# Sixteen mixing-gate projections moved from the last into the second stage of a hybrid decoder step

## The chip, the cores and the metric

The kernel runs on the 8 cores of one Trainium2 chip. Each core works alone, on its own 256 of the 2048 prompt positions (two tiles of 128, tile c and tile 8 + c for core c) and on one of the 8 sampled sequences of 8 tokens. The metric is the device time of one execution in microseconds, that of the slowest core. The engines are TensorE (PE: matmuls; PEld: its weight loads), VectorE (DVE), ScalarE (ACT), GpSimd (POOL) and SyncE (SP), whose queue issues nearly all transfers between the memory (HBM) and the on-chip memory (SBUF). Matmul results lie in PSUM, in 8 banks of 512 fp32 columns.

## What is computed

One decoder layer with two token mixers side by side, cut to what matters:

```python
h = rms_norm(x, norm_g)
z = h @ w_in          # N_IN = 5280 columns, split into:
q_r, k_r, v_r, g_r, c_q, c_kv, k_pe, g_m, mg_r, mg_m = jnp.split(z, ...)   # mg_r, mg_m: 1024 columns each
ret_o, ret_state = ret_mixer(rope(q_r), rope(k_r) * RET_DK**-0.5, v_r)     # retention, 4 heads of 128
p_ret = (head_rms(ret_o) * silu(g_r)) @ w_br_ret
q = (rms_norm(c_q, q_norm_g) @ w_uq)                                       # latent attention, 8 heads
c_kv = rms_norm(c_kv, kv_norm_g)
mla_o = mla_mixer(q_nope, rope(q_pe), c_kv, rope(k_pe), w_uk, w_uv) * silu(g_m)
p_mla = mla_o @ w_br_mla
merged = jax.nn.sigmoid(mg_r) * p_ret + jax.nn.sigmoid(mg_m) * p_mla
y = x + merged @ w_out                                                     # then the final rms_norm
```

Outputs are y, the new latents, rotary keys and retention states, for the prompt and for the samples; the samples attend to 4096 cached positions that are fetched by a page table.

## The kernel before

Every fp32 product is made of three matmuls of split operands (`three`, lines 101 to 105): each operand has a high part (a rounded copy, made by ScalarE) and a low part (the difference, made by VectorE or GpSimd), and high x high, high x low and low x high are added up in PSUM. So each weight of 128x1024 that comes in costs a high part and a low part before TensorE can use it.

Four functions follow each other, with a barrier of all engines between them, where the semaphores of a stage are also given back (`kit`, line 73):

- `front`: the projections of all 17 tiles of tokens. `units` (line 122) is the order of the projections: for each tile keys (KU), values (VU) and latents (CU), and between them the core's own feature blocks (`own`: queries, c_q, the SiLU gates). The own activations stand transposed in `f_xo`, [128, 8, 264] high and low, 264 being the 256 prompt and 8 sampled tokens. SP walks the same list: behind each unit it may store the split latents of a tile (`store_c`, line 341), and behind the keys of the sampled tile DEC it issues the loads of the second stage (`load_ahead`, line 364). `XO` is a copy of `f_xo` in memory, stored behind (CU, 6). `state_behind` (line 798) finishes the new state on VectorE. GpSimd gathers the cached rows: three gathers of 1 MB behind (CU, 13), the fourth and the rotary rows behind (VU, 14).
- `middle`: retention of the own tiles, the query heads, and the whole attention of the sampled tokens. `STEPS` (line 957) is one list that each engine walks in its own way: an engine executes the part of a step that is its own, in the order of the list. The steps are the masked products (`ra`, `rm`, `ro`), the sampled state (`snew`, `da`, `dm`, `do`), the 8 query heads (`head`: product on TensorE, copy on ScalarE, rotation on VectorE, high part on ScalarE, low part on GpSimd), norms, `turn` (transposing 512 gathered keys), `score`, then softmax and `value`. SP loads the up-projections and stores the sampled state, and then loads the latents of all tiles for the third stage (`e_ct`).
- `attend`: the attention of the prompt. Its SP queue loads, near its end, the first four weights of the last stage into the ring `e_w`, `w_out` (4 MB) into `e_wo`, and `XO` back into `e_xo`.
- `merge`: for each of 8 blocks d of 128 output channels, two gate projections (24 matmuls each, on `e_xo`) and one branch projection (2 x 4 x 3 = 24 matmuls, on the outputs of both mixers), in the order of `LOADS` (line 1921). Its `STEPS` (line 1966) are `split` (ScalarE high, VectorE low part of a weight, two ahead of its use), `gate` (TensorE, then a sigmoid on ScalarE), `branch`, `mix` (VectorE multiplies and adds, ScalarE and VectorE split the sum) and `out` (ScalarE high, VectorE low part of one row block of w_out); behind them `y` (the output product in 3 groups x 2 halves) and `norm`. A weight is loaded into the ring of four when the one four before it has been split.

## Time and profile before

| what | us |
|---|---|
| runs of the kernel | 725.67, 741.97, 744.29 (median 741.97) |
| the profiled execution, its own time | 723.03 |
| its span (slowest core, 4) | 721.2 |
| spans of the 8 cores | 709.8 to 721.2 |
| TensorE busy in the span | 647.1 |
| VectorE, ScalarE, GpSimd busy | 418.3, 305.9, 106.7 |
| first stage, by TensorE | 0 to 337.9 |
| second stage | 347.9 to about 455 |
| third stage | about 456 to 606 |
| last stage | 609.0 to 721.2 |

Spans and windows count from the first instruction of the core shown. The rest of the 723.03 us lies around the span. The chain of work that the page follows back from the last instruction is short in this trace (it holds a few per cent of the span), so the argument goes by the stretches, the groups of instructions and the order of time.

### The profile page before, as it was taken

The page shows a single profiled execution, that of the slowest core. Times are in us where ns is not written, and L with a number is a line of the kernel's source. Part 1 is how long each engine was busy: PE and PEld are TensorE (multiplying, and loading weights), DVE is VectorE, ACT ScalarE, POOL GpSimd, SP SyncE. Part 2 cuts the span into 40 slices and gives each one's busy share as a digit, 9 for nine tenths or more (in the row PEclk, how much of TensorE's full clock was granted, in tenths as well). Part 3 has the DMA queues.
Part 4 walks back from the last instruction along what each step waited for, and adds up shares of the span by engine and source line. Part 5 has one row for each costly group of instructions (what it writes and reads, how often), then busy time and mean ns, then how long its engine had stood idle before and what let it go on. Part 6 is the DMA issues. An engine that isn't in the chain of part 4 may idle for free. (4 is left out here: it accounts for less than half of the span.)

```text
span 721.2 us, 10759 instructions; the slowest of 8 cores (709.8 to 721.2 us)
## 1 busy us (share of the span) xinstructions
PE 647.1 (90%) x3923; PEld 563.9 (78%) x3923; DVE 418.3 (58%) x833; ACT 305.9 (42%) x605; POOL 106.7 (15%) x153
## 2 busy tenths in 40 slices
PE   2988999999999999997597777799999986899995
PEld 2867888988999998873596656687879775899964
DVE  4544566566454443244366786677877785477532
ACT  4522443344333231121342566367665665455411
POOL 0014222212201221411142302200000001000000
PEclk9998999999999999999586798899999998999998
DMA  8772324473324411624307200400000194755000
GB/s 251 224 231 90 111 86 140 141 245 118 113 74 154 126 31 40 215 97 118 112 1 222 86 1 0 121 1 1 1 1 1 39 316 152 237 192 184 28 30 32
DMA packets 43844, 78.66 MB, mean 109 GB/s; under 512 B 7520, under 2 KB 27376, under 8 KB 43152
## 3 DMA queue, kind: packets, MB, share of 16 engines
q1 hardware_dynamic: 43072, 73.25, 32.6%
q0 software_dynamic: 720, 4.72, 1.9%
q8 instruction: 32, 0.52, 0.3%
q14 instruction: 20, 0.16, 0.1%
HBM read 68.08 MB, written 9.87 MB: 108 GB/s over the span
## 5 line engine op out<-in xcount | busy, mean ns | idle before, releaser
L103 PE MATMUL f_bank<-f_w,f_xt 128*128 128x512 f32 (+1 forms) x336 | 124.0, 369 | 14.3 <-DVE f_w L677 14.3
L104 PE MATMUL f_bank<-f_w,f_xt 128*128 128x512 f32 (+1 forms) x336 | 122.0, 363 | 0.0
L105 PE MATMUL f_bank<-f_w,f_xt 128*128 128x512 f32 (+1 forms) x336 | 121.8, 363 | 0.0
L103 PEld LDWEIGHTS f_bank<-f_w,f_xt 128*128 128x128 f32 x336 | 64.2, 191 | 23.6 <-issue 12.7
L105 PEld LDWEIGHTS f_bank<-f_w,f_xt 128*128 128x128 f32 x336 | 64.1, 191 | 9.6
L104 PEld LDWEIGHTS f_bank<-f_w,f_xt 128*128 128x128 f32 x336 | 64.3, 191 | 8.7
L575 ACT ACTIVATE m_kw_hi<-f_kr 128x512 fp32r<-128x512 f32 (+2 forms) x20 | 11.0, 565 | 87.7 <-POOL f_kr L473 87.7
L1737 ACT ACTIVATE t_prob<-t_bank,t_nm 128x512 f32<-128x512 f32 x48 | 32.9, 694 | 26.6 <-DVE t_nm L1793 26.5
L1761 DVE TENSOR_TENSOR t_pt<-t_bank,t_pt 128x512 fp32r<-128x512 f32 x48 | 33.0, 688 | 13.7 <-ACT t_pt L1717 13.1
L731 DVE TENSOR_TENSOR m_kw_lo<-f_kr,m_kw_hi 128x512 fp32r<-128x512 f32 (+1 forms) x16 | 11.1, 691 | 47.7 <-ACT m_kw_hi L575 47.7
L2058 DVE TENSOR_TENSOR y_w_lo<-e_w,y_w_hi 128x1024 fp32r<-128x1024 f32 x23 | 27.4, 1221 | 14.2 <-ACT y_w_hi L2017 14.2
L609 ACT ACTIVATE f_pt<-f_bank 32x128 fp32r<-32x128 f32 x16 | 4.3, 267 | 72.2 <-PE f_bank L930 66.2
L103 PE MATMUL f_bank<-f_xo,f_wb 128*128 128x264 f32 x120 | 34.2, 285 | 0.0
L104 PE MATMUL f_bank<-f_xo,f_wb 128*128 128x264 f32 x120 | 34.1, 284 | 0.0
L103 PE MATMUL y_bank<-e_xo,y_w_hi 128*128 128x264 f32 x120 | 34.1, 284 | 0.0
L104 PE MATMUL y_bank<-e_xo,y_w_hi 128*128 128x264 f32 x120 | 34.0, 284 | 0.0
L105 PE MATMUL f_bank<-f_xo,f_wb 128*128 128x264 f32 x120 | 34.0, 283 | 0.0
L105 PE MATMUL y_bank<-e_xo,y_w_lo 128*128 128x264 f32 x120 | 34.0, 283 | 0.0
L1882 PE MATMUL t_bank<-t_pt,t_v 128*128 128x256 f32 x192 | 31.7, 288 | 1.0 <-ACT t_o L1717 1.0
L1868 PE MATMUL t_bank<-m_ident,t_prob 128*128 128x128 f32 x192 | 29.0, 273 | 3.5 <-ACT t_prob L1737 3.3
L1882 PEld LDWEIGHTS t_bank<-t_pt,t_v 128*128 128x128 f32 x192 | 28.0, 189 | 4.0 <-issue 1.2
L1717 ACT ACTIVATE t_pt<-t_bank 128x512 fp32r<-128x512 f32 x48 | 28.8, 601 | 3.6 <-PE t_bank L1868 3.0
(410 smaller groups left out, 1766.4 us busy)
## 6 DMA issues: line engine op xcount, KB each, us to landing
f_raw<-in_w_in SPq DMA_DIRECT2D x23, 512.0 KB, 6.3
e_w<-in_w_in SPq DMA_DIRECT2D x16, 512.0 KB, 4.7
f_x<-in_x_turned SPq DMA_DIRECT2D x14, 512.0 KB, 4.4
f_rows<-in_x_all SPq DMA_DIRECT2D x14, 512.0 KB, 5.4
between_CT<-f_ct SPq DMA_DIRECT2D x32, 128.0 KB, 4.0
e_ct<-between_CT SPq DMA_DIRECT2D x8, 512.0 KB, 9.4
e_w<-in_w_branch SPq DMA_DIRECT2D x8, 512.0 KB, 4.4
e_wo<-in_w_out SPq DMA_DIRECT2D x1, 4096.0 KB, 20.4
```

Source lines behind the costliest of these rows:

```text
L103: pe.matmul(out, lh, rh, start=start, stop=False)
L104: pe.matmul(out, lh, rl, start=False, stop=False)
L105: return pe.matmul(out, ll, rh, start=False, stop=stop)
L575: i = a.activation(kw[0][0:r, c], kr[0:r, c], ACT.Copy, scale=far)
L609: a.activation(pt[0][:], bk[0:ROPE, 7, KL:KL + P], ACT.Copy).then_inc(S["cth"], 1)
L731: v.tensor_tensor(kw[1][0:r], kr[0:r], kw[0][0:r].bitcast(F32), ALU.subtract).then_inc(S["klo"], 1)
L1717: a_.activation(out, src, ACT.Copy).then_inc(S[name], 1)
L1737: a_.activation(prob[:, u % 2, b], bk[:, b], ACT.Exp, bias=nm[:, u % 2, e:e + 1], accum_out=total[:, u // PER, u % PER, b:b + 1]).then_inc ...
L1761: v.tensor_tensor(out, src, hi.bitcast(F32), ALU.subtract).then_inc(S[name], 1)
L1868: i = t.transpose(bk[:, bank(s), j * P:(j + 1) * P], prob[:, u % 2, b, j * P:(j + 1) * P], ident[:])
L1882: i = t.matmul(bk[:, VALUES, n * 2 * P:(n + 1) * 2 * P], vv[:, k, (2 * a + e) % HALF], pt[b][:, j].rearrange("p x q -> p (x q)"), start=k ...
L2058: v.tensor_tensor(wt[i % 3][1][:], raw[i % RING][:], wt[i % 3][0][:].bitcast(F32), ALU.subtract).then_inc(S["wlo"], 1)
```

## The change

It leaves the products as they are and moves 16 of them.

- The gate projections of `merge` become steps of `middle`: `gs` i (high part of gate weight i on ScalarE, low part on GpSimd), `gm` i (24 matmuls), `ge` i (ScalarE copies the result out of PSUM, SP stores it to `ZG` in memory). There are two raw buffers and two pairs of split ones. SP loads weight 0 at the end of `front`, weight 1 first thing in `middle`, and weight i + 1 behind the store of gate i - 1. The activations stay in SBUF (`E["xo"]`, in the arena); `XO` and its store and load are gone. Gates 0 to 7 share PSUM bank 4, the others alternate between banks 5 and 7.
- The sampled retention's small products move from bank 4 to a corner of bank 5. The query weights are split in four parts of 256 columns (`uq`) instead of three row blocks, and the query gain is multiplied into c_q instead.
- `front`: the order of the last units, the place of `state_behind` and of `store_c` for the last prompt tile; the stores of the sampled latents, rotary keys and of the prompt's state are issued at the start of `middle`. Gathers 2 and 3 of the cached rows move to `middle`, to GpSimd's step `gated`.
- `merge` is left with the 8 branch weights. It loads the gates' results as `z` (in place of `e_xo`) and applies the sigmoid to four at a time (`sig`). The low part of `out` goes from VectorE to GpSimd. The ring of four holds branch weights only.

```diff
@@ front
-    for e in SCAN[2:-1]:
+    for e in SCAN[2:-2]:
         units += [(KU, e)] + own(6 <= e < 14)
         units += [(VU, e), (CU, e)] + own(6 <= e < 13)
-    units += [(KU, DEC), (CU, DEC), (VU, DEC)]
+    units += [(KU, TILES - 1), (VU, TILES - 1), (KU, DEC), (CU, TILES - 1), (CU, DEC), (VU, DEC)]
@@ front, load_ahead
                 sp.dma_start(E["gm"][:], T["GM"][:, :, OWN:TOK].rearrange("a p t -> p a t")).then_inc(E["sem"]["tab2"], 16)
+                load_gate(sp, T, E, 0)
@@ front, SP
-                    if pk == KU and pi > 1:
-                        store_c(SCAN[max(order(pi) - 1, 0)])
+                    if pk == KU and 1 < pi < DEC or (pk, pi) == (CU, DEC):
+                        store_c(SCAN[order(pi) - 1])
-                    if (pk, pi) == (CU, 6):
-                        sp.wait_ge(S["xlo"], 2 * (PREP.index(DEC) + 1))
-                        for x in range(2):
-                            sp.dma_start(T["XO"][x].rearrange("k p t -> p k t"), xo[x][:].bitcast(F32)).then_inc(xo_st, 16)
-                    if (pk, pi) == (CU, DEC):
-                        sp.wait_ge(S["send"], RH)
-                        sp.dma_start(T["st_p"].rearrange("h d v -> d h v"), ks[:].rearrange("p (h d) -> p h d", h=RH)).then_inc(send_st, 16)
-                        store_c(DEC)
@@ middle
+    def gate(i):
+        return [("gm", i)] + [("gs", i + 1)] * (i + 1 < NGATES)
+    STEPS = [("uq", 0), ("gs", 0), ("weights", 0), ("ra", 0), ("ra", 1), ("uq", 1), ("qsum", 0), *gate(0), ("snew", 0), ("ge", 0), ("qbc", 0), ("rm", 0), *gate(1), ("da", 0), ("rm", 1),
+             ("dm", 0), ("ge", 1), ("head", 0), ("ra", 2), ("ra", 3), *gate(2), ("head", 1), ("ge", 2), ("uq", 2), ("ro", 0), ("rm", 2), *gate(3), ("head", 2), ("ge", 3), ("ro", 1), ("rm", 3),
+             ("head", 3), ("uq", 3), *gate(4), ("do", 0), ("ro", 2), ("ge", 4), ("head", 4), ("ro", 3), *gate(5), ("head", 5), ("ge", 5), ("rsum", 0), ("head", 6), *gate(6), ("hr", 0),
+             ("head", 7), ("ge", 6), ("rbc", 0), *gate(7), ("turn", 0), ("turn", 1), ("ge", 7), ("gated", 0), ("ql", 0), ("ups", 0), *gate(8), ("new", 0), ("ge", 8)]
     for b in range(NB):
         STEPS += [("score", b)] + [("turn", b + 2)] * (b + 2 < NB)
+        STEPS += [*gate(9 + b), ("ge", 9 + b)] * (9 + b < NGATES)
@@ middle, SP
+            load_gate(sp, T, E, 1)
+            sp.dma_start(T["st_p"]...)
+            for i in range(NGATES):
+                if 0 < i < NGATES - 1:
+                    sp.wait_ge(S["gate"], i)
+                    load_gate(sp, T, E, i + 1)
+                sp.wait_ge(S["ge"], i + 1)
+                sp.dma_start(T["ZG"][i], zg[i % 2][:]).then_inc(zg_st[i % 2], 16)
+                if i == 5:
...
@@ middle, GpSimd
                 elif s == "gated":
+                    g.wait_ge(S["head"], NH)
+                    g.wait_ge(S["dod"], 1)
+                    for k in range(2, GATHERS):
+                        gather(g, T, E, k)
+                elif s == "gs":
+                    g.wait_ge(S["ghi"], i + 1)
+                    g.tensor_tensor(gw[i % 2][1][:], graw[i % 2][:], gw[i % 2][0][:].bitcast(F32), ALU.subtract).then_inc(S["glo"], 1)
@@ middle, ScalarE
+                elif s == "gs":
+                    a.wait_ge(came[f"gate{i % 2}"], 16 * (i // 2 + 1))
+                    copy(gw[i % 2][0][:], graw[i % 2][:], "ghi")
+                elif s == "ge":
+                    a.wait_ge(S["gate"], i + 1)
+                    if i > 1:
+                        a.wait_ge(zg_st[i % 2], 16 * (i // 2))
+                    copy(zg[i % 2][:], bk[:, PE_BANK[i], 0:TOK], "ge")
@@ middle, TensorE
+                elif s == "gm":
+                    t.wait_ge(S["glo"], i + 1)
+                    if i > 0:
+                        t.wait_ge(S["ge"], i if PE_BANK[i] == PE_BANK[i - 1] or i < 2 else i - 1)
...
+                    for k in range(NKT):
+                        j = three(t, bk[:, PE_BANK[i], 0:TOK], hi[:, k], lo[:, k], xo[0][:, k], xo[1][:, k], k == 0, k == NKT - 1)
+                    j.then_inc(S["gate"], 1)
@@ merge
+        STEPS = [("split", 1), ("sig", 0)]
+        for d in range(DT):
+            STEPS += [("split", d + 2)] * (d + 2 < NL) + [("branch", d)] + [("sig", d // 2 + 1)] * (d % 2 == 0 and d < DT - 2) + [("mix", d), ("out", d)]
@@ merge, GpSimd (before: the same instruction on VectorE)
+                if s[0] == "out":
+                    d = s[1]
+                    g_.wait_ge(S["ohi"], d + 1)
+                    g_.tensor_tensor(wo[1][:, d], wo_raw[:, d], wo[0][:, d].bitcast(F32), ALU.subtract).then_inc(S["olo"], 1)
@@ merge, ScalarE
+                elif s[0] == "sig":
+                    q = slice(4 * s[1], 4 * s[1] + 4)
+                    a.wait_ge(z_in[s[1] // 2], 16)
+                    a.activation(z[:, q], z[:, q], ACT.Sigmoid).then_inc(S["sig"], 1)
```

## Rows read from the trace of the kernel before

**Rows 1.** The page: span, and granted TensorE clock in 40 slices.

```profile
span 721.2 us, 10759 instructions; the slowest of 8 cores (709.8 to 721.2 us)
...
PEclk9998999999999999999586798899999998999998
```

**Rows 2.** Stretches: us, then busy us of PE, PEld, DVE, ACT, POOL; clock, DMA.

```profile
0.00:337.90 337.90, 318.57 (x1824) 276.37 (x1824) 169.43 (x357) 112.41 (x217) 70.53 (x117) 0.99 0.44 135
337.90:347.80 9.90, 0.07 (x2) 0.00 (x0) 1.17 (x3) 0.43 (x2) 0.14 (x1) 0.59 0.98 325
347.80:363.50 15.70, 13.59 (x72) 12.54 (x73) 9.24 (x19) 7.22 (x12) 4.97 (x10) 0.50 0.04 12
363.50:406.10 42.60, 34.38 (x223) 31.22 (x221) 29.43 (x72) 16.01 (x40) 16.42 (x16) 0.78 0.40 130
406.10:429.30 23.20, 22.44 (x113) 15.70 (x112) 18.06 (x34) 15.41 (x29) 1.69 (x1) 0.89 0.00 1
609.00:683.10 74.10, 71.80 (x577) 71.59 (x578) 46.98 (x58) 39.39 (x62) 0.35 (x2) 0.98 0.50 164
683.10:721.20 38.10, 29.69 (x129) 21.40 (x127) 13.03 (x22) 6.10 (x11) 1.68 (x3) 0.92 0.08 29
```

**Rows 3.** Order of time, TensorE: first of the second stage, last score.

```profile
347.86 0.55 PE L103 MATMUL d_bank<-m_qr_hi,m_kt_hi 128*128 128x256 f32 x1 [9.88 <-PEq L81]
...
427.56 0.50 PE L1532 MATMUL d_bank<-d_lt_hi,d_ql 128*128 128x512 f32 x1 [0.64 <-DVE e_pt L1241]
```

**Rows 4.** Order of time, SP's queue: start of `load_ahead`, last store of the first stage.

```profile
333.60 0.46 SPq L368 DMA_DIRECT2D e_q_gain<-in_q_norm_gain  x1
...
345.56 0.54 SPq L356 DMA_DIRECT2D out_pe_s<-m_ke  x1
```

**Rows 5.** Groups of instructions of the last stage, 609 to 683.1 us; then VectorE in time.

```profile
L103 PE MATMUL y_bank<-e_xo,y_w_hi 128*128 128x264 f32 x120 | 34.1, 284 | 0.0
...
L2058 DVE TENSOR_TENSOR y_w_lo<-e_w,y_w_hi 128x1024 fp32r<-128x1024 f32 x23 | 27.4, 1221 | 14.2 <-ACT y_w_hi L2017 14.2
L2017 ACT ACTIVATE y_w_hi<-e_w 128x1024 fp32r<-128x1024 f32 x23 | 24.0, 1048 | 4.2 <-DMA e_w<-in_w_in 2.6 <-PEq L81 1.6
...
L2065 DVE TENSOR_TENSOR y_mm<-y_bank,y_sg 128x528 f32<-128x528 f32 x7 | 5.0, 708 | 2.6 <-PE y_bank L105 2.5
...
L2067 DVE TENSOR_TENSOR y_mm<-y_mm 128x264 f32<-128x264 f32 x7 | 3.0, 433 | 0.2
...
L2032 ACT ACTIVATE y_m<-y_mm 128x264 fp32r<-128x264 f32 x7 | 2.9, 409 | 0.0
...
688.75 0.69 DVE L2084 TENSOR_TENSOR y_x<-y_x,y_bank 128x512 f32<-128x512 f32 x1 [1.62 <-PE y_bank L105]
```

**Rows 6.** Order of time, GpSimd and VectorE side by side in the second stage.

```profile
400.92 2.41 POOL L1105 TENSOR_TENSOR n_ro_lo<-d_os,n_ro_hi 128x1056 fp32r<-128x1056 f32 x1 [9.73 <-ACT n_ro_hi L1127]
...
401.29 0.29 DVE L1241 TENSOR_TENSOR d_ql<-d_bank,d_ql 128x128 fp32r<-128x128 f32 x1 [0.62 <-ACT d_ql L1127]
401.70 2.68 DVE L1241 TENSOR_TENSOR d_qp<-d_qpf,d_qp 32x64 fp32r<-32x64 f32 x2
```

**Rows 7.** Transfers: KB each, us to landing; at 379, last stage's weights, at 299.

```profile
e_uk<-in_w_uk SPq DMA_DIRECT2D x1, 512.0 KB, 4.0
...
DMA to landing us min/median/max: 3.5/4.6/9.7
...
between_CT<-f_ct SPq DMA_DIRECT2D x2, 128.0 KB, 7.5
```

**Rows 8.** Order of time, ScalarE: one query head.

```profile
370.57 0.37 ACT L1127 ACTIVATE d_qf<-d_bank 64x264 f32<-64x264 f32 x1
372.36 0.42 ACT L1127 ACTIVATE n_qa_hi<-d_qf 128x264 fp32r<-128x264 f32 x1 [1.42 <-DVE d_qf L1309]
```

**Rows 9.** Order of time, ScalarE: a transposed key block's copy, and the table load.

```profile
396.43 0.60 ACT L1127 ACTIVATE d_lt_hi<-d_bank 128x512 fp32r<-128x512 f32 x1 [0.17 <-PE d_bank L1514]
...
406.37 1.28 ACT L1213 ACT_TABLE_LOAD   x1
```

More of the change, by code:

```diff
@@ L1039, in middle @@
         lat_in = [came[f"lat{k}"] for k in range(GATHERS)]
+        zg_st = [sem(f"d_zg_st{u}") for u in range(2)]
         st_out = T["stored"]["state_s"]
@@ L1042, in middle, with small @@
         block = ctx.enter_context(nc.Block())
+        SMALL = [slice(3 * P + k * RH * DEC_T, 3 * P + (k + 1) * RH * DEC_T) for k in range(3)]
+        def small(k, h):
+            return slice(SMALL[k].start + h * DEC_T, SMALL[k].start + (h + 1) * DEC_T)
         def key_tile(b, j):
@@ L1076, in _ @@
                     sp.dma_start(E["ct"][x][:, :, c].bitcast(F32), T["CT"][x, :, :, c].rearrange("c p t -> p c t")).then_inc(came[f"ct{b}"], 16)
+            for u in range(2):
+                sp.wait_ge(zg_st[u], 16 * (NGATES // 2))
             sp.wait_ge(st_out, 16)
@@ L1398, in _ @@
                 elif s == "up":
+                    for u in range(2):
+                        v.wait_ge(zg_st[u], 16 * (NGATES // 2))
                     v.wait_ge(S["rinv"], 2)
@@ L1897, in _, with load_gate, load_branch, gather @@
                     t.matmul(bk[:, bank(s)], ones[:], dg[:].rearrange("p n q -> p (n q)"), start=True, stop=True).then_inc(S["norm"], 1)
[L1900 to L1910 removed]
+NGATES = 2 * D_MODEL // P
+def load_gate(sp, T, E, i):
+    c = NKT * (MGCOL + i % 2 * D_MODEL + i // 2 * P)
+    sp.dma_start(E["graw"][i % 2][:], T["w_in"][:, c:c + NKT * P]).then_inc(E["sem"][f"gate{i % 2}"], 16)
+def load_branch(sp, T, to, d, arrived):
+    sp.dma_start(to[:], T["w_branch"][:, d * D_MODEL:(d + 1) * D_MODEL]).then_inc(arrived, 16)
+def gather(g, T, E, k):
+    g.indirect_dma_start(out=E["lat"][:, k], out_offset=None, in_=T["lat_pool"],
+                         in_offset=bass.IndirectOffsetOnAxis(ap=E["idl"][:, k:k + 1], axis=0)).then_inc(E["sem"][f"lat{k}"], 16)
 def merge(nc, T, M, N, E):
@@ L1949, in merge @@
         bk = ps("y_bank", [P, 8, BLK])
-        names = "half blank filled whi wlo ohi olo gate sig branch mul add mhi mlo y dec dadd res sq mean rs fin".split()
+        names = "half blank filled whi wlo ohi olo sig branch mul add mhi mlo y dec dadd res sq mean rs fin".split()
         S = {x: sem("y_" + x) for x in names}
-        tab, xo_in, out_in, y_st = sem("y_tab"), E["sem"]["xo"], E["sem"]["out"], T["stored"]["y"]
+        tab, z_in, out_in, y_st = sem("y_tab"), [E["sem"][f"z{x}"] for x in range(2)], E["sem"]["out"], T["stored"]["y"]
         block = ctx.enter_context(nc.Block())
@@ L1961, in used @@
             if i > 2:
-                kind, d, x = LOADS[i - 3]
-                eng.wait_ge(S[kind], 2 * d + x + 1 if kind == "gate" else d + 1)
-        STEPS = [("split", 1)]
-        for i, (kind, d, x) in enumerate(LOADS):
-            STEPS += [("split", i + 2)] * (i + 2 < NL) + [(kind, d, x)]
-            if kind == "branch":
-                STEPS += [("mix", d), ("out", d)]
+                eng.wait_ge(S["branch"], i - 2)
+        STEPS = [("split", 1), ("sig", 0)]
+        for d in range(DT):
+            STEPS += [("split", d + 2)] * (d + 2 < NL) + [("branch", d)] + [("sig", d // 2 + 1)] * (d % 2 == 0 and d < DT - 2) + [("mix", d), ("out", d)]
         for g in ORDER:
@@ L1982, in _ @@
                 if i == RING:
-                    sp.wait_ge(S["gate"], 1)
+                    sp.wait_ge(S["branch"], 1)
                 if i > RING:
                     sp.wait_ge(S["wlo"], i - RING)
-                load_projection(sp, T, raw[i % RING], LOADS[i], w_in[i % RING])
+                load_branch(sp, T, raw[i % RING], i, w_in[i % RING])
             for n, g in enumerate(ORDER):
```

195 lines of the change are left out of this document (84 added, 111 removed).

## The prediction

> **What bounds the kernel now.** I read the stretches of the span first, then the groups of instructions of the last stage, then the order of time around each seam. The profiled core spans 721.2 us and its granted clock falls mostly in the slices around the middle [rows 1]. By stretches [rows 2] the last stage up to its first output product (609.0 to 683.1 us) has TensorE busy 71.8 of 74.1 us at clock 0.98: it is bound by TensorE. The second stage is not: from 347.8 to 429.3 us TensorE leaves 11.1 us idle, and the clock there is 0.50, 0.78 and 0.89. Between the first two stages TensorE does nothing for 9.9 us. So there is a place to move work from and a place to move it to. What is left open is who would be last once it is there.
>
> **The first seam.** TensorE ends the first stage at 337.9 and starts again at 347.86 [rows 2, 3]. SP issues its last store at 345.56 for 0.54 us, behind loads for the second stage that it began at 333.60 [rows 4]; 1.7 us later all engines go on. After the change the order of the last units lets SP begin these loads once the keys of the sampled tile are projected. Two wide units of some 5.6 us and a narrow one stood between; now the loads begin about 9 us earlier, one more load (0.4 us of issue) is added, and the prompt tile's six stores follow, whose data are there at about 332 to 333. I put their landing at 340 and the start of the second stage at 341.7: **6 us less** (3 if the full queue holds the stores as it held the last ones, 7 if TensorE's own end at 337.9 is what counts). The three stores for the sampled rows and the state go out behind the seam, where only the end of the second stage waits for them. The copy of the activations out to memory and its wait go too; nobody waited for it, so it is costed at nothing.
>
> **The moved matmuls.** 16 gates of 24 matmuls are 384. The rows group them by line and operand (120 with a freshly split weight on each of three lines, 24 with the first one) at 0.284 us each, but they overlap: 577 matmuls in 71.8 us of busy TensorE are 0.124 us each [rows 2, 5]. So all cost 47.8 us and leave a stage that they bound.
>
> **The last stage without them.** Per d TensorE keeps 24 matmuls, 3.0 us. The other engines' chain for one d is in order on both queues: ScalarE high part of a branch weight 1.05, VectorE its low part 1.22, product with the gates 0.71, sum 0.43, ScalarE high part of the sum and its 8 columns 0.6, ScalarE high part of an output weight 1.05, and only then the next high part [rows 5]. That is 5.1 us added up; ScalarE's and VectorE's overlaps trim it to 4.9. The sigmoids (1.1 us for four gates, by width) fit into ScalarE's waits. GpSimd now takes the output weight's low part, 2.4 us: it took 2.41 us for 1056 columns [rows 6]. The same rows show what this does to VectorE. While GpSimd ran that instruction, VectorE's subtraction with one operand in PSUM took 0.29 us, but two 32x64 subtractions with both operands in SBUF took 2.68 us, from 401.70 on, and GpSimd's instruction ended at 403.3, in the middle of them. So VectorE's low part of the next weight, which wants to start 1.1 us behind GpSimd, waits 1.3 us: 6.3 us per d. First sum at 7.0 us from the stage's start, 5 more steps of 6.3 with 0.5 for a fill, then two shorter ones behind GpSimd: the last low part lies at 51.5, its product ends at 52.7. Before, the product that takes it was evicted from 688.75 on [rows 5], 79.7 us from the start. **27 us less**; 38 if GpSimd holds nobody up (4.9 a step), 24 if it costs double. TensorE's share falls under a half there, and a first output product at half clock gives back **2 us**.
>
> The Trainium skill (SBUF — State Buffer, section "Who interferes with whom") says that a VectorE instruction with two SBUF inputs and a GpSimd instruction that reads SBUF exclude each other for a whole instruction. By it the figure is 27, without it 38; the rows bear it out.
>
> **The second stage with them.** Each gate needs: load of its weight (SP), high part (ScalarE), low part (GpSimd, 2.4), 24 matmuls, copy out of PSUM (ScalarE, 0.4), store (SP). Two raw buffers are in use, and SP issues load i+2 only behind the store of gate i, so behind ScalarE's copy i. In ScalarE's order the high part i+2 stands in front of copy i+1. So copy i+1 can't come sooner after copy i than: store issue 0.45, load 4.2, high part 1.05, copy 0.4, handoffs 0.2: **6.3 us**. The load: one of 512 KB in this stage landed after 4.0, those of the last stage after 3.5 to 9.7, median 4.6 [rows 7]; 4.2 is nearest to one that is alone behind a small store. TensorE's 3.0 us and GpSimd's 2.4 us lie beside it. So does the bank that gates 0 to 7 share: each then waits for the copy before it, and 3.0 after that is under 6.3. The query weights, now split in four parts of 768 columns instead of three of 1024, cost both engines the same as before (3072 columns), and the gain moves onto an instruction that ran anyway: nothing.
>
> The skill's same page (section "The DMA setup-cost knee") gives a fixed 2 us and 436 GB/s, so 3.2 us for 512 KB: as an estimate that makes the step 5.3. No row shows a load that fast; the sum by it would be 15 us lower.
>
> What stands on ScalarE between a high part and the next copy is not hidden under the load and is added. Heads 1, 2, 5 and 7: one head holds ScalarE from 370.57 to 372.78, 2.2 us [rows 8], and VectorE's sum in it has two SBUF operands while GpSimd has just begun a gate's low part, 1.1 more: 4 x 3.3 = 13.2. The two transposed key blocks, six copies of 0.6 with their waits [rows 9]: 4.2. The new rows with the table load of 1.28 [rows 9]: 3.9. The masks and the query scale in gate 1, the sampled outputs in gate 4, head 0: 2.8, 2.9 and 1.0, estimates. Behind gate 5 SP also issues the state's store and two loads of 512 KB in front of load 7: 3.1. Behind gate 7 GpSimd issues two gathers of 1 MB; while such gathers ran, a store of only 128 KB took 7.5 us to land [rows 7], 3.5 more than 512 KB alone, and the weight's load shares the DMA engines with them here; I take 4. On GpSimd itself these gathers wait for the last head and the sampled outputs, both done by then; behind them stand the low part of the retention output, the three instructions on the up-projections and the low part of gate 9, which all have time until the score steps. Sum of these: 35.1. First copy at 11 us (four products, the small sums and the first gate, all at half clock as now). 11 + 15 x 6.3 - 0.8 (the last has no load to wait for) + 35.1 - 0.4 = 139.4 us to the last score, where now it starts at 79.7 (427.56 less 347.86) [rows 3]. That is +59.7; I take **58**, as ScalarE may slip a wait under another. In the score steps alone a step of 2.8 us becomes 6.3. What is late next is everything behind the last score, unchanged in length: the values, the keys' loads (now behind the last gate, 4 MB inside the 22 us that follow) and the third stage.
>
> **Sum.** 721.2 - 6 + 58 - 27 + 2 = 748.2 of span; 1.8 us lie around the span in this execution (723.0): **750 us**. The plain runs of before are 725.67, 741.97 and 744.29, so the profiled execution lies with the lowest and 2.6% under the median; 2% (about what a measurement of this kernel can tell from no change) is 14.5 us.
>
> **Rivals.**
> 1. *TensorE stays the bound, and the change pays* (the other side). If loads and splits are always early, stage two grows by 47.8 less its idle 11.1 and less what half clock costs: 15.7 + 18.7 + 5.1 us at half [rows 2] would save some 17. That is +20, and with 27 to 38 less in the last stage the time is 723 - 6 + 20 - 32 = 705 (699 to 710). For it: GpSimd is busy only 23 us before 429.3. Against it: the step of 6.3 is longer than TensorE's 3.0 for each gate and the 2.8 of a score. The point that decides is stage two's growth of 31: a mean step of 6.7 us from copy 0 on, where I have 8.6.
> The Trainium skill (TensorE: Matmul & The Clock Gate, "What's actually happening") has activity release a throttle that is the default; denser matmuls would so bring the full clock, this rival's 17 us. The seam's rows agree: 0.99 before it, 0.59 and 0.50 behind it.
> 2. *Half the waits slip under each other.* The 35 us become 18 and the last stage gives 32: 723 - 6 + 42 - 32 = 727, no change to be told.
> 3. *The emptier last stage loses its clock for good.* TensorE is then at half clock through the output products, 29.7 us busy of 38.1 [rows 2]; I add 12: 762. For it: the clock fell in stage two wherever TensorE paused; against it: output products are dense.
>
> **Chances.** Forecast 0.45, rival 3 0.10, rival 2 0.25, rival 1 0.20. So faster by over 2%: 0.20, within: 0.25, slower: 0.55. Bounds: stage two +28 (loads at 3.5, no lock, half the rest) to +70, last stage -38 to -24, seam -7 to -3, clock 0 to +12. All low together is 706, all high 778. For 8 in 10 I take 715 to 770; rival 1 is what mostly falls out. The forecast's own range is 738 to 762.
>
> **What would show it.** Right: SP's gate loads in stage two 6 to 13 us apart, each behind a copy of the gate before last; ScalarE waiting for their landing at the high parts; 6.3 us from score to score; two-SBUF-operand work on VectorE drawn out beside GpSimd; last score near 139 us into the stage; in the last stage 6.3 us per d with TensorE half idle; second stage at 341.7. Wrong: TensorE busy through stage two, copies under 6.7 us apart on average, or ScalarE never waiting for a load there. The seam's step is wrong if TensorE's gap stays near 10 us.

## The result and the profile after

The changed kernel takes 752.0 us (median of 4 runs, 750.6 to 754.1). The kernel before took 723.6 and 725.7, and 742.0 and 744.3 in two more runs. The ratio is 1.038 with a 95% interval of 1.033 to 1.043: slower. The forecast was 750. In some runs the cores of one die have a lower granted clock and the time is longer, so times and ratios leave those runs out (with them the kernel before has a median of 733.8), and for the gathers apart and the first seam alone, where the profiled run is one, cores 4 to 7 are read, the die at the higher clock.

The head of the page, the gates' matmuls and the loads of their weights, the slowest core being core 5 now:

```profile
span 750.4 us, 10775 instructions; the slowest of 8 cores (741.0 to 750.4 us)
...
PEclk9998999999999999997978879977999999988989
...
L103 PE MATMUL d_bank<-e_xo,e_gw_hi 128*128 128x264 f32 x128 | 41.3, 322 | 12.9 <-ACT d_zg L1139 9.3
...
L1124 POOL TENSOR_TENSOR e_gw_lo<-e_gw_raw,e_gw_hi 128x1024 fp32r<-128x1024 f32 x16 | 37.9, 2366 | 42.5 <-ACT e_gw_hi L1139 42.5
...
e_gw_raw<-in_w_in SPq DMA_DIRECT2D x16, 512.0 KB, 3.9
```

Stretches (us; busy us of PE, PEld, DVE, ACT, POOL; clock; DMA) up to the first score, the score steps, the rest of the second stage, and the last stage up to and from its first output product:

```profile
344.10:438.26 94.16, 75.88 (x508) 72.61 (x508) 46.34 (x91) 35.67 (x71) 47.08 (x37) 0.79 0.32 102
438.26:480.95 42.69, 41.55 (x276) 35.44 (x276) 17.80 (x35) 24.31 (x41) 14.86 (x7) 0.94 0.33 97
480.95:511.40 30.45, 20.68 (x111) 17.53 (x109) 14.61 (x27) 14.37 (x26) 4.80 (x3) 0.73 0.42 143
663.90:716.30 52.40, 37.98 (x217) 35.04 (x218) 32.20 (x40) 24.27 (x37) 19.49 (x10) 0.83 0.21 71
716.30:750.40 34.10, 25.93 (x104) 18.16 (x103) 10.12 (x17) 4.63 (x8) 1.69 (x3) 0.90 0.09 32
```

The same stretches of the kernel before, where the last stage ran from 609.0 [rows 2] to its first eviction at 688.75 [rows 5]:

```profile
347.90:406.08 58.18, 47.91 (x293) 43.67 (x293) 38.67 (x90) 23.16 (x52) 21.29 (x25) 0.71 0.30 98
406.08:427.56 21.48, 20.85 (x108) 14.86 (x107) 17.37 (x32) 15.33 (x28) 1.71 (x1) 0.88 0.00 1
427.56:455.90 28.34, 18.80 (x108) 15.77 (x108) 15.29 (x28) 14.04 (x25) 4.75 (x2) 0.82 0.00 1
609.00:688.70 79.70, 77.40 (x601) 76.14 (x602) 49.86 (x63) 40.87 (x65) 0.35 (x2) 0.98 0.46 153
```

The account by stages, in the two profiled executions: the second stage begins 3.8 us earlier (344.1 for 347.9), takes 167.3 us for 108.0, the third 0.6 less, the last 86.5 for 112.2. That is -3.8 + 59.3 - 0.6 - 25.7 = +29.2, the difference of the spans (750.4 and 721.2). What the reader is to see in the stretches: TensorE's busy time in the second stage grew from 87.6 to 138.1 us, by 50.5, and its idle time from 20.4 to 29.2, by 8.8. The second stage did not absorb the 384 matmuls; it got them whole and some waiting on top. In the last stage TensorE's busy time fell by 37.6 us (63.9 for 101.5) and not by the 47.8 of the moved matmuls, as those that stay run more slowly there: 0.175 us each up to the first output product at clock 0.83, where it was 0.129 at 0.98.

Order of time of the score steps (start, us, what, and idle time before it):

```profile
452.50 0.39 ACT L1139 ACTIVATE d_zg<-d_bank 128x264 f32<-128x264 f32 x1
452.92 0.33 SPq L1065 DMA_DIRECT2D between_ZG<-d_zg  x1
453.29 0.43 SPq L1944 DMA_DIRECT2D e_gw_raw<-in_w_in  x1
...
455.03 0.37 PE L103 MATMUL d_bank<-e_xo,e_gw_hi 128*128 128x264 f32 x1
...
457.14 1.06 ACT L1139 ACTIVATE e_gw_hi<-e_gw_raw 128x1024 fp32r<-128x1024 f32 x1 [1.09 <-DMA e_gw_raw<-in_w_in]
...
458.20 0.39 ACT L1139 ACTIVATE d_zg<-d_bank 128x264 f32<-128x264 f32 x1
458.28 2.37 POOL L1124 TENSOR_TENSOR e_gw_lo<-e_gw_raw,e_gw_hi 128x1024 fp32r<-128x1024 f32 x1 [3.42 <-ACT e_gw_hi L1139]
```

This is the loop that was forecast: copy, store, load, high part, copy. The load is there 3.85 us after its issue began, ScalarE waits 1.09 for it, and the next copy follows 5.70 after the last. But TensorE's own work in a step is just as long: the gate takes 3.1 us, the score and the transposed block take the rest, and in four steps from copy to copy it is never idle:

```profile
452.50:475.49 22.99, 22.99 (x165) 19.91 (x164) 10.56 (x20) 14.25 (x24) 9.47 (x4) 1.00 0.39 116
```

From this trace alone either could be called the bound.

Two waits of ScalarE for a gate's weight, in order of time:

```profile
412.24 1.06 ACT L1139 ACTIVATE e_gw_hi<-e_gw_raw 128x1024 fp32r<-128x1024 f32 x1 [5.73 <-DMA e_gw_raw<-in_w_in]
...
435.39 1.06 ACT L1139 ACTIVATE e_gw_hi<-e_gw_raw 128x1024 fp32r<-128x1024 f32 x1 [7.63 <-DMA e_gw_raw<-in_w_in]
```

What TensorE waited for up to the first score (the view of waits: us in total, times, longest):

```profile
PE d_bank L103 <- ACT d_zg L1139: 9.3, 3, 5.8
PE d_bank L1580 <- DVE d_pn L1264: 5.7, 1, 5.7
```

The first of the two loads is gate 7's, which SP issues behind the state's store and the two up-projection loads; the second is gate 9's and shares the DMA engines with the two gathers. ScalarE stands at both with the gate copy and the new rows' copies behind it, and TensorE waits 5.8 and 5.7 us.

The last stage, VectorE beside GpSimd:

```profile
679.10 2.40 POOL L2044 TENSOR_TENSOR y_wo_lo<-e_wo,y_wo_hi 128x1024 fp32r<-128x1024 f32 x1 [3.75 <-ACT y_wo_hi L2078]
...
680.00 2.58 DVE L2099 TENSOR_TENSOR y_w_lo<-e_w,y_w_hi 128x1024 fp32r<-128x1024 f32 x1 [1.39 <-ACT y_w_hi L2060]
...
682.50 0.69 DVE L2106 TENSOR_TENSOR y_mm<-y_bank,e_z 128x528 f32<-128x528 f32 x1
...
688.63 0.69 DVE L2106 TENSOR_TENSOR y_mm<-y_bank,e_z 128x528 f32<-128x528 f32 x1
```

The branch weight's low part, 1.22 us before [rows 5], takes 2.58: it begins inside GpSimd's low part of the output weight and ends 1.08 us after it, and so do all five that meet one. A step per d takes 6.13 us.

The end of the first stage and the start of the second:

```profile
333.47 0.44 PE L913 MATMUL f_bank<-m_ident,f_cn 128*128 128x128 f32 x2 [2.97 <-DVE f_cn L756]
...
334.55 0.63 PE L103 MATMUL f_bank<-f_w,e_xo 128*8 128x512 f32 x1
...
344.07 0.36 PE L103 MATMUL d_bank<-m_qr_hi,m_kt_hi 128*128 128x256 f32 x1 [2.61 <-PEq L81]
```

The gap of 9.9 us [rows 3] is 2.6 now, but TensorE's own end came later, at 341.5 for 337.9: it waits 2.97 us for the prompt tile's scaled latents, since only a narrow unit stands between their projection and their transposes, and the first matmuls of the values' projection behind it take 0.63 us each where later ones take 0.40.

### The profile page after: what moved, and what is told of

It is laid out like the page before. It is cut to its first block and busy times, and to the rows that moved or that the text cites. A ratio compares the mean times of both kernels' runs of the same rounds, so it can differ in the third digit from the quotient of the medians.

```text
span 750.4 us, 10775 instructions; the slowest of 8 cores (741.0 to 750.4 us)
## 1 busy us (share of the span) xinstructions
PE 661.2 (88%) x3923; PEld 575.7 (77%) x3923; DVE 407.3 (54%) x810; ACT 311.2 (41%) x610; POOL 162.7 (22%) x177
## 5 line engine op out<-in xcount | busy, mean ns | idle before, releaser
L103 PE MATMUL d_bank<-e_xo,e_gw_hi 128*128 128x264 f32 x128 | 41.3, 322 | 12.9 <-ACT d_zg L1139 9.3
L1124 POOL TENSOR_TENSOR e_gw_lo<-e_gw_raw,e_gw_hi 128x1024 fp32r<-128x1024 f32 x16 | 37.9, 2366 | 42.5 <-ACT e_gw_hi L1139 42.5
L713 DVE TENSOR_TENSOR m_kw_lo<-f_kr,m_kw_hi 128x512 fp32r<-128x512 f32 (+1 forms) x16 | 11.1, 692 | 53.1 <-ACT m_kw_hi L559 53.1
L104 PE MATMUL d_bank<-e_xo,e_gw_hi 128*128 128x264 f32 x128 | 39.5, 309 | 0.0
L105 PE MATMUL d_bank<-e_xo,e_gw_lo 128*128 128x264 f32 x128 | 39.4, 308 | 0.0
L103 PEld LDWEIGHTS d_bank<-e_xo,e_gw_hi 128*128 128x128 f32 x128 | 27.7, 216 | 14.2 <-issue 10.7
L103 PE MATMUL f_bank<-e_xo,f_wb 128*128 128x264 f32 x120 | 34.2, 285 | 0.0
L457 POOL TENSOR_TENSOR f_kr<-f_kr,m_ks 128x512 f32<-128x512 f32 (+1 forms) x17 | 21.8, 1285 | 56.6 <-DVE m_ks L705 56.6
L104 PE MATMUL f_bank<-e_xo,f_wb 128*128 128x264 f32 x120 | 34.1, 284 | 0.0
L105 PE MATMUL f_bank<-e_xo,f_wb 128*128 128x264 f32 x120 | 34.0, 283 | 0.0
L1750 POOL TENSOR_TENSOR e_w_lo<-e_w,e_w_hi 128x1024 fp32r<-128x1024 f32 x1 | 2.4, 2352 | 141.5 <-ACT e_w_hi L1755 141.5
L468 POOL TENSOR_TENSOR f_crs<-f_cst,f_half 128x1 f32<-128x1 f32 (+1 forms) x17 | 9.3, 549 | 107.3 <-DVE f_cst L736 107.3
```

Source lines behind the costliest of these rows:

```text
L103: pe.matmul(out, lh, rh, start=start, stop=False)
L104: pe.matmul(out, lh, rl, start=False, stop=False)
L105: return pe.matmul(out, ll, rh, start=False, stop=stop)
L457: g.tensor_tensor(kr[0:r], kr[0:r], ks[0:r], ALU.add).then_inc(S["kadd"], 1)
L468: g.tensor_tensor(crs[0:r], cst[0:r], half[0:r], ALU.pow).then_inc(S["crr"], 1)
L713: v.tensor_tensor(kw[1][0:r], kr[0:r], kw[0][0:r].bitcast(F32), ALU.subtract).then_inc(S["klo"], 1)
```

## Experiments

The second stage by version, from TensorE's first matmul in it to its first in the next one. The slowest core is the one profiled in the rows; the eight cores of one execution differ by up to 9 us (half the matmuls), so a difference of 2 or 3 us on one core is to be read beside the median. "Low on VectorE" and "copies at once" contain the earlier load too.

| version | time, us (ratio) | slowest core, us | median of 8 cores, us |
|---|---|---|---|
| before | (1) | 108.0 | 108.9 |
| changed | 752.0 (1.038) | 167.3 | 165.7 |
| earlier load | 740.5 (1.024) | 156.7 | 154.3 |
| no gate loads | 738.7 | 154.1 | 153.6 |
| half the matmuls | 747.4 | 166.4 | 162.2 |
| no loads, half the matmuls | 727.5 | 142.6 | 142.6 |
| low on VectorE | 740.3 (1.020) | 153.7 | 150.0 |
| copies at once | 740.4 (1.021) | 154.4 | 151.9 |
| all four edits | 725.9 (1.001) | 153.0 | 149.0 |
| and gate 9's split later | 723.1 (1.001) | 149.7 | 145.5 |
| and the gathers later | 723.9 (1.002) | 150.0 | 146.8 |

### Is it the loads or TensorE?

The load of gate i+2 begins when gate i's matmuls are done, no longer behind its copy and store:

```diff
-                if 0 < i < NGATES - 1:
-                    sp.wait_ge(S["gate"], i)
-                    load_gate(sp, T, E, i + 1)
+                if i + 2 < NGATES:
+                    sp.wait_ge(S["gate"], i + 1)
+                    load_gate(sp, T, E, i + 2)
```

> One edit on the changed kernel: SP issues the load of gate i+2 as soon as gate i's matmuls are done, no longer behind the copy and the store of gate i; the load so starts 0.4 (copy) plus 0.4 (store issue) us earlier, and at gates 7 and 9 several us earlier, ahead of the two up-projection loads and of the two gathers. Theory A (the loop of load, split and copy sets the pace, as predicted): each step is 0.8 shorter, the score step falls from 5.7 to about 4.9 to 5.1, last score 137 us into the second stage becomes 115 to 120, time about 732. Theory B (TensorE sets the pace, the load loop only ties with it, and what is lost beside its work are two late loads): the score step stays 5.7, only the waits of 5.8 us (gate 7's matmuls) and 5.7 us (the new rows) shrink; last score at 127 to 131, time about 743.

Measured: 740.5 us, ratio to the kernel before 1.024 (1.020 to 1.027), so some 10 us under the changed kernel. The second stage takes 156.7 us for 167.3. Order of time in the score steps:

```profile
446.55 1.06 ACT L1139 ACTIVATE e_gw_hi<-e_gw_raw 128x1024 fp32r<-128x1024 f32 x1 [0.57 <-DMA e_gw_raw<-in_w_in]
448.13 0.33 SPq L1944 DMA_DIRECT2D e_gw_raw<-in_w_in  x1
448.13 0.39 ACT L1139 ACTIVATE d_zg<-d_bank 128x264 f32<-128x264 f32 x1 [0.53 <-PE d_bank L105]
...
453.86 0.39 ACT L1139 ACTIVATE d_zg<-d_bank 128x264 f32<-128x264 f32 x1 [0.33 <-PE d_bank L105]
```

The score step stays (5.73, from 448.13 to 453.86) though ScalarE now waits for TensorE at each copy. All that was gained lies ahead of it: from copy 5 to 6 it is 9.9 us instead of 13.8, from 7 to 8 and from 8 to 9 it is 10.3 and 4.2 instead of 14.2 and 6.7, and the first score starts 84.9 us into the stage instead of 94.2. The last score comes at 125.2 where it came at 137.9 (here and below by its last matmul, on the rotary part; its first starts 1.0 earlier, 136.9 in the changed kernel). The step and the time are theory B's; the last score is earlier than the 127 to 131 that B gave, and not as early as A's 115 to 120.

No gate loads at all from gate 2 on (ScalarE's part of the edit; SP's loads are taken out, and GpSimd's low part reads the same buffer):

```diff
-                    a.wait_ge(came[f"gate{i % 2}"], 16 * (i // 2 + 1))
-                    copy(gw[i % 2][0][:], graw[i % 2][:], "ghi")
+                    if i < 2:
+                        a.wait_ge(came[f"gate{i % 2}"], 16)
+                    else:
+                        a.wait_ge(S["gate"], i - 1)
+                    copy(gw[i % 2][0][:], graw[i % 2][:] if i < 2 else gw[i % 2][1][:].bitcast(F32), "ghi")
```

> Gates 2 to 15 load no weight: both split instructions run as before, over the data that the buffer holds (the gates' values are left out so). The load is thereby out of every loop and off the DMA engines. Theory A: ScalarE no longer waits, copies come as soon as the matmuls allow; last score from 137 down to 110 or less. Theory B: score step 5.7 as before, gates 7 and 9 no longer late; last score at 125 to 128, that is 9 to 12 us less, hardly more than from the earlier load.

Measured: 738.7 us (one run), second stage 154.1, 2.6 under the earlier load and by the median of the cores 0.7; last score at 126.9, within theory B's range. Two copies of the score steps:

```profile
442.35 0.39 ACT L1136 ACTIVATE d_zg<-d_bank 128x264 f32<-128x264 f32 x1 [1.24 <-PE d_bank L105]
...
448.05 0.39 ACT L1136 ACTIVATE d_zg<-d_bank 128x264 f32<-128x264 f32 x1 [1.22 <-PE d_bank L105]
```

5.70 again, now without any load. So theory A as the sole bound falls: taking its loop away changes the score step by nothing.

Half of each gate's matmuls, everything else kept:

```diff
-                    for k in range(NKT):
+                    for k in range(0, NKT, 2):
```

> Each of the 16 gates does 12 of its 24 matmuls (every second block of the contraction is left out), all loads, splits, copies, stores and waits as in the changed kernel. Takes 192 matmuls, 23.8 us at 0.124 each, from TensorE. Theory A: the load loop still takes 5.7 a step: copy to store to load to high part to copy; the score step stays at 5.3 to 5.7 and the last score moves by under 8 us. Theory B: score step 4.2, last score 137 down to 113 to 118. If both loops are of the same length, the step falls by less than 0.5 here and in the run with the earlier load alike.

Measured: 747.4 us (one run), second stage 166.4 for 167.3. Order of time of a score step:

```profile
452.32 0.37 ACT L1139 ACTIVATE d_zg<-d_bank 128x264 f32<-128x264 f32 x1
453.09 0.43 SPq L1944 DMA_DIRECT2D e_gw_raw<-in_w_in  x1
456.79 1.06 ACT L1139 ACTIVATE e_gw_hi<-e_gw_raw 128x1024 fp32r<-128x1024 f32 x1 [1.91 <-DMA e_gw_raw<-in_w_in]
...
457.75 0.37 ACT L1139 ACTIVATE d_zg<-d_bank 128x264 f32<-128x264 f32 x1
```

192 matmuls less, nearly 24 us of TensorE's work at full clock, and the stage is 0.9 us shorter, by the median of the cores 3.5. The step is 5.43, as was expected of two loops of the same length: the load loop takes over at once. ScalarE's waits for gate weights add up to 33.6 us where they were 25.5. So theory B as the sole bound falls too. The two loops are 5.72 and 5.43 long, and only taking both away can show it.

Both edits together:

> No gate loads and half the matmuls together: gates 2 to 15 split what their buffers hold, and each gate does 12 of 24 matmuls. Each alone left the copies of gates 1 to 8 some 10 us apart. If in the score steps the load loop and TensorE's work are equally long (5.45 measured with half the matmuls, 5.72 with no loads), only taking both away shortens the step: 4.2 to 4.5 here. In the front part (gates 0 to 8) theory A2 says: neither loads nor matmuls set it, but the work of the heads and masks that stands in order around every gate on ScalarE, VectorE and GpSimd; the copies stay 8 to 10 us apart, copy 8 comes at 78 to 86 us where it comes at 87. Theory B2 (TensorE or loads, whichever is longer): copy 8 at under 70.

```profile
439.47 0.39 ACT L1136 ACTIVATE d_zg<-d_bank 128x264 f32<-128x264 f32 x1
...
443.86 0.36 ACT L1136 ACTIVATE d_zg<-d_bank 128x264 f32<-128x264 f32 x1
```

4.39 a step, as expected of the tie; second stage 142.6, the faster of two runs 727.5 us. TensorE still leaves only 0.3 us of such a step idle (busy 20.49 of 21.89 in five of them), and what sets the 4.39 was not looked into. In the front part copy 8 comes at 81.3 us (e1: 86.7; changed kernel: 96.0), inside what theory A2 said. From the first score on, loads and matmuls explain the step; ahead of it they explain only the late loads (10 us) and 5 more.

### What stands in the front part

Gate low parts on VectorE, on top of the earlier load (GpSimd's lines go, VectorE's come):

```diff
-                elif s == "gs":
-                    g.wait_ge(S["ghi"], i + 1)
-                    g.tensor_tensor(gw[i % 2][1][:], graw[i % 2][:], gw[i % 2][0][:].bitcast(F32), ALU.subtract).then_inc(S["glo"], 1)
+                elif s == "gs":
+                    v.wait_ge(S["ghi"], i + 1)
+                    low(gw[i % 2][1][:], graw[i % 2][:], gw[i % 2][0][:], "glo")
```

> The earlier load as before it, and the gates' low parts on VectorE (1.23 us) in place of GpSimd (2.36). If GpSimd's low parts hold up VectorE's small instructions with two SBUF operands (an 8x32 one took 2.1 us, a head's sum 1.3) and so the heads, the front part gets shorter: copy 8 from 86.7 to 78 to 82 us, time 5 to 8 us under the earlier load's 742. If VectorE's own load counts (16 x 1.23 = 20 us more on it), the time stays within 3 us of it or grows.

Measured: 740.3 us, ratio 1.020 (1.017 to 1.023), against 1.024 (1.020 to 1.027) without it; copy 8 at 84.1 for 86.7, stage 153.7 for 156.7. The two intervals overlap, but the medians of the eight cores show it too: copy 8 at 81.4 for 85.7, stage 150.0 for 154.3. So GpSimd's low parts do hold the front part up. In the changed kernel an 8x32 subtraction takes 2.13 us beside GpSimd's low part of gate 2 and ends with it:

```profile
361.97 2.36 POOL L1124 TENSOR_TENSOR e_gw_lo<-e_gw_raw,e_gw_hi 128x1024 fp32r<-128x1024 f32 x1
362.25 2.13 DVE L1264 TENSOR_TENSOR d_adx_lo<-d_ad,d_adx_hi 8x32 fp32r<-8x32 f32 x1 [1.60 <-ACT d_adx_hi L1139]
```

With GpSimd's low parts of the gates gone it takes 1.27. But all this costs the stage 3 to 4 us, and the time fell by less than the 5 to 8 expected.

The copy of each gate directly behind the next high part, on top of the earlier load (one of nine such moves in the order of steps):

```diff
-             *gate(2), ("head", 1), ("ge", 2), ("uq", 2),
+             *gate(2), ("ge", 2), ("head", 1), ("uq", 2),
```

> The earlier load as before it, and ScalarE copies each of gates 0 to 8 out of its bank directly behind the next high part, not behind a head's or a mask's steps. Gate 3's matmuls waited 3.4 us for copy 2 and ran at half clock then, 5.6 us in place of 3.1. If ScalarE's place for the copy is what spaces the gates, copies come under 9 us apart and the last score at 117 to 121 where it is 125, time about 736. If ScalarE now waits for the matmuls in front of head work that others need, it is the same or slower (742 to 748).

Measured: 740.4 us, ratio 1.021 (1.016 to 1.025) against 1.024; copy 8 at 80.7, but the last score only 2.3 us earlier (122.9 for 125.2), since the step from copy 8 to copy 9 grew from 4.2 to 7.7. The stage's median is 2.4 shorter. The six us expected are not there in the total.

### The last stage

The output weight's low part back on VectorE, in the changed kernel:

```diff
-                if s[0] == "out":
-                    d = s[1]
-                    g_.wait_ge(S["ohi"], d + 1)
-                    g_.tensor_tensor(wo[1][:, d], wo_raw[:, d], wo[0][:, d].bitcast(F32), ALU.subtract).then_inc(S["olo"], 1)
+                elif s[0] == "out":
+                    d = s[1]
+                    v.wait_ge(S["ohi"], d + 1)
+                    v.tensor_tensor(wo[1][:, d], wo_raw[:, d], wo[0][:, d].bitcast(F32), ALU.subtract).then_inc(S["olo"], 1)
```

> The output weight's low part in the last stage goes back from GpSimd to VectorE, one part of the change undone. If the shared access of VectorE and GpSimd is what stretches VectorE's low part from 1.23 to 2.6 us there, it is 1.2 again, the step per d falls from 6.14 to about 4.9, seven steps make 8 to 9 us less in the last stage (86.5 to 78), time about 743. If VectorE's queue is what counts (its work per d grows from 4.3 stretched to 4.2 us in order), the step stays above 5.8 and the time within 2 us.

Measured: 744.6 us, ratio 1.032 (1.028 to 1.035). All instances of the branch weight's low part (min/median/max ns), then the last stage in two stretches:

```profile
L2095 DVE TENSOR_TENSOR y_w_lo<-e_w,y_w_hi x7: 1216/1218/1226, 665.5 to 694.4; 128x1024 fp32r<-128x1024 f32 x7
```

```profile
664.40:708.20 43.80, 35.57 (x217) 33.16 (x218) 30.50 (x48) 24.28 (x37) 0.36 (x2) 0.87 0.28 85
708.20:740.40 32.20, 24.03 (x104) 16.82 (x102) 10.14 (x17) 4.63 (x8) 1.69 (x3) 0.96 0.09 34
```

VectorE has eight instructions more and the part up to the first output product is 8.6 us shorter, 43.8 for 52.4; the products behind it run at clock 0.96 for 0.90 and take 1.9 less. The whole stage takes 76.0 us for 86.5, by the median of the cores 76.8 for 85.4, and a step per d 4.98. The time shows 7.5 us of it: on the slowest core the second stage, which this edit doesn't touch, took 170.0 for 167.3. Moving work off the busier engine was what made that engine slower.

### Putting them together

Earlier load, both low parts on VectorE, copies at once:

> Earlier load, gates' low parts and the output weights' low parts on VectorE, copies at once. From the single effects: 742 of the earlier load, 7.5 less in the last stage (744.5 against 752 for that edit alone), and what the two edits of the front part give together. If both help as hoped 725; if neither does 734. The kernel before is at 722.8 on this chip: a version that beats it would need all of them in full.

Measured: 725.9 us against 725.1, ratio 1.001 (0.999 to 1.004): the whole loss is back and no more. The second stage takes 153.0 us; the single gains (10.6, 3.0 and 2.3) would make it 151.4. One reason is in the trace of this version: gate 9's low part on VectorE now meets GpSimd's of the up-projection, ahead of the new rows' tiny ones:

```profile
422.86 2.35 POOL L1121 TENSOR_TENSOR e_uk_lo<-e_uk,e_uk_hi 128x1024 fp32r<-128x1024 f32 x1
422.98 3.31 DVE L1261 TENSOR_TENSOR e_gw_lo<-e_gw_raw,e_gw_hi 128x1024 fp32r<-128x1024 f32 x1 [1.11 <-ACT e_gw_hi L1136]
```

With gate 9's split moved behind the new rows:

> The version with all four edits, and gate 9's split moved behind the new rows in the order of all engines. In the run before it VectorE's low part of gate 9 took 3.31 us (GpSimd was at the up-projections' low part) ahead of the new rows' tiny low parts, TensorE waited 2.4 us for those at half clock, and copy 9 came 12.4 us after copy 8. If that place is the cause, the step 8 to 9 falls to about 8, the last score from 125.7 to 121, time 721. If the late load of gate 9 counts (2.8 us of wait), nothing is gained: 725.

Copy 9 comes 9.3 us after copy 8 instead of 12.4 (about 8 was expected), the last score at 122.6 for 125.7 us, the stage takes 149.7 for 153.0 (median 145.5 for 149.0). So the place was a cause. The time can't tell it from the kernel before: ratio 1.001 (0.993 to 1.008).

The same, with both gathers issued behind the up-projections' low part on GpSimd:

> The version with gate 9's split behind the new rows, and both gathers issued behind the up-projections' low part on GpSimd, some 10 us later, so that the loads of gates 8 and 9 are alone on the DMA engines. If the gathers still delay gate 9's load there (2.8 us of wait), 1 to 3 us less than that version; if they are early enough either way, the same within 1 us. Price from the other side: GpSimd's retention low part and casts come earlier.

Gate 9's load lands after 3.9 us where it took 9.1, and yet: second stage 150.0 for 149.7, ratio 1.002 (0.994 to 1.009). With the earlier load and the other edits in place the gathers no longer matter. No version that keeps the moved gates was faster than the kernel before.

### Two terms of the sum by themselves

The gathers of the second stage, one behind gate 9's low part, one behind gate 11's:

> The changed kernel with the second stage's two gathers issued one behind the low part of gate 9 and one behind that of gate 11, all else unchanged. The load of gate 9 took 8.8 us beside the gathers and its high part waited 7.6. If they are the cause (I put 4 us on them), the load lands in about 4, copy 9 comes 5 us earlier (98 us into the stage where it was 102.7), the last score at 132 to 133, and stage two is 4 to 5 us shorter; if the gathers only move the wait onto loads 10 and 12, the last score stays within 2 us of 137.

Its three runs took 760.0 to 792.2 us, all with cores 0 to 3 at clocks of 0.83 to 0.91, so the time says nothing of the edit. On core 7 the high part of gate 9 waits 2.50 us for its weight, where the same core waited 7.17 in the changed kernel (cores 4 to 6: 2.5 to 2.7 for 7.2 to 7.6):

```profile
423.53 1.06 ACT L1139 ACTIVATE e_gw_hi<-e_gw_raw 128x1024 fp32r<-128x1024 f32 x1 [2.50 <-DMA e_gw_raw<-in_w_in]
```

Copy 8 follows copy 7 after 8.7 us instead of 13.9, 5.2 less, while the score steps in which a gather runs take 7.4 us instead of 5.7. Two such steps give 3.4 back. Core 7 is the best of the four: over cores 4 to 7 that step is 9.8 us on average for 14.0, the part from copy 8 to the last copy 44.5 for 40.9, and the stage 164.9 for 165.4. So the gathers are the cause of that wait, and moved into the tied loops they cost nearly all of it again.

The first stage's part of the change alone, on the kernel before:

> The kernel before with the first stage's part of the change alone: the order of the last units, the prompt tile's stores behind the sampled tile's latents, the three stores of the sampled rows and of the state in the second stage; the gates stay in the last stage. Predicted for this part: 6 us less. In the changed kernel's trace the second stage starts at 344.1 against 347.9, 3.8 less, as TensorE's own end moved from 337.9 to 341.5: it waits 3.0 us for the scaled latents of the prompt tile and projects the last tile's values at half clock behind it. If the predicted 6 us are right and the rest is scatter between executions, the ratio to the kernel before is 0.991 to 0.993; if the end of TensorE's own work takes part of it back, 3 to 4 us, 0.995; if nothing depends on the seam, 1.000.

The ratio, 1.014 (1.006 to 1.022), can't be put down to the edit: it rests on two runs of this version in which cores 2 and 3 had clock 0.91, against two of the kernel before in which all had 0.94 or more. The cores at the higher clock can be compared. The profiled run of this version, cores 4 to 7:

```profile
core 4: 714.0 us, clock 0.958
core 5: 714.4 us, clock 0.950
core 6: 710.2 us, clock 0.953
core 7: 716.0 us, clock 0.956
```

On them the second stage starts at 339.3, 340.6, 338.7 and 343.1, and in the kernel before at 347.9, 344.2, 345.3 and 342.7, with spans of 717.1 to 721.2. That looks like 5 us. But the runs of both kernels that were taken side by side don't bear it out: cores 4 to 7 span 716.0 us on average in 8 runs of this version, and 715.9 in the 10 runs of the kernel before in which they had that clock; the slowest of the four takes 718.3 and 719.8 on average. Each average has a standard error of 0.6 to 0.7. So this part alone is worth 0 to 2 us and not the 6 that were forecast, and the earlier start in the profiled runs may be chance. (Two parts of the seam are missing here: the copy of the activations out to memory stays, and gate 0's load is not there.)

## Why the prediction came out as it did

**Time and sign: right.** 750 forecast, 752.0 measured. By the spans, 29.2 us more were measured where the terms made 27: the seam gave 2.2 less than forecast, the second stage cost 1.3 more, and the last stage and the third gave 0.7 and 0.6 more.

**The first seam: mis-sized.** The forecast was 6 us less and a start at 341.7. It is 3.8 less in the profiled executions, start 344.1; over all eight cores the median start is 341.4 for 344.1, 2.7 less; and with this part alone the cores' spans were 0 to 2 us shorter. The step that failed is that TensorE's own end was left where it was. The same reordering that frees SP takes away the cover between the prompt tile's projection and its transposes: 2.97 us of wait, and matmuls 0.43 us apart behind it for 0.23.

**The moved matmuls: right.** 47.8 us forecast; TensorE's busy time grew by 50.5 in the second stage. That the rest is matmuls at half clock is likely (gates 0 and 3 took 5.7 and 5.6 us where others took 3.1), but was not tested.

**The last stage: right in mechanism and size.** First product's eviction at 52.7 us into the stage forecast, 52.4 measured; 6.3 a step forecast, 6.13 measured; 2 us given back at a lower clock forecast, 34.1 for 32.5 measured, at clock 0.90 for 0.91. The undoing of the GpSimd part gave 43.8, where "38 if GpSimd holds nobody up" said 41.7. The Trainium skill (SBUF — State Buffer, section "Who interferes with whom") has a VectorE instruction with two SBUF inputs contend with a GpSimd instruction that reads SBUF, and calls the lock exclusive; the 2.58 and 1.22 us of the same instruction agree with it, and so does its end 1.08 us after GpSimd's.

**The second stage: the total right, its construction half wrong.** +58 forecast, +59.3 measured; first copy at 11 forecast, 10.8 measured; last score at 139 forecast, 136.9 measured. The step that failed was "6.3 us: store issue 0.45, load 4.2, high part 1.05, copy 0.4, handoffs". The loop exists and measured 5.43 with half of TensorE's gate work gone; the load was mis-sized (3.85 for 4.2, and 3.70 there), and the handoffs are nil. What the forecast did not see is that in the score steps TensorE's 3.0 for the gate and 2.8 for the score, both in its text, add up to a loop as long as that. It laid the 3.0 "beside" the load, which is true only for the load of one gate and not for the score.

In the front part the step that failed is the base itself. Nine times 6.3 plus 35.1 of other work made 91.8 us from copy 0 to copy 9, and 91.9 were measured, but not in that division: without a single gate load after gate 1 it is still 81.9 (copies at 11.1 and 93.0). That the two figures agree to 0.1 us is luck. The loads were hidden beside the heads' and masks' work except where the text had named something in their way: the up-projections' loads (3.1 forecast, 3.9 measured as the step from copy 5 to 6) and the gathers (4 forecast, 4.2 measured as the mean over cores 4 to 7, 2.9 to 5.4). What paces the front part besides is not settled. TensorE is busy 75.9 of its 84.9 us with the earlier load, partly at half clock; on the slowest core halving the matmuls and dropping the loads brings 5 us, the low parts on VectorE 3 and the copies at once 2.

The Trainium skill (SBUF — State Buffer, section "The DMA setup-cost knee") gives, as an estimate, 3.2 us for such a load; in the changed kernel the fastest landed after 3.5 us over all cores, the median after 3.8, and the fastest of any version after 3.3. So every measured load took longer than that estimate.

**The rivals.** Rival 1, TensorE stays the bound and the stage grows by 20, fell on its sum, not on its mechanism: TensorE was one of the two bounds, but neither its 11 us of idle time nor the half clock were filled. The clock up to the first score rose only from 0.71 to 0.79, and idle time grew. The 17 us that it counted on from the clock are not there. With the four edits and gate 9's split later the stage still grows by 41.7 us on the slowest core (36.6 by the medians) where it said 20. Rival 2 fell with 59.3 for its 42. Rival 3 fell: the clock is 0.90 behind the first output product, and it was 0.91 there before.

## What to carry to other kernels

Work moved out of a stage that one engine bounds is worth there only what the next chain leaves (25.7 us here, of 47.8 moved; 36 once GpSimd no longer held VectorE up). Where it goes it can cost its full length and more: 59.3 us here, and still about 40 after four rearrangements, though TensorE had stood idle for 20.4 us in that stage. When a step can be accounted for by two loops of the same length, take both away before naming one: here either one alone gave at most 0.3 us of a step, both gave 1.3. A load issued behind a store that waits for a copy is late by that whole chain: issue it where its buffer comes free, which here was one move of three lines and 10 us.

## What the runs showed of the hardware that was not expected

Fewer matmuls ran more slowly: in the run with half of them and no loads a gate of 12 took 3.0 us at some places and 1.7 at others, and the clock up to the first score was 0.73 where it was 0.82 with the earlier load alone. In the changed kernel a gate of 24 took 3.1 us mostly, and gate 3, behind a wait of 3.4, took 5.6. So part of what is taken off TensorE comes back as slower matmuls. And a VectorE low part of 128x1024 that starts while GpSimd's runs ends 1.08 us after GpSimd's, whenever it started: 0.90 us into a GpSimd instruction of 2.40 it took 2.58, 0.12 us into one of 2.35 it took 3.31, and alone 1.22. What such a meeting costs is thus what is left of GpSimd's instruction, less 0.1 us, which is what one needs for estimating it before a move.
